# Projection stage: order of the value weight loads, release of each half, and a later place for the products for sums of squares

## What was changed

The four loads of a `v` entry come in the order of quarters 2, 3, 0, 1, and the product takes the buffer that belongs to its k-tiles. A buffer with quarter 2 or 3 is released by product t = 3 of its entry, one with quarter 0 or 1 by t = 7 as before. TensorE holds the last step for the sum of squares that a slot brings and issues it at its next call of `form`, which is the next slot of the entry, or the start of the next entry.

```diff
@@ projection_plan
             e['w'] = list(range(len(loads), len(loads) + 4))
-            loads += [('v', (m, q), i) for q in range(4)]
+            loads += [('v', (m, q), i) for q in (2, 3, 0, 1)]
@@ pe
     def pe(e, w):
+        held = []
+
         def form(steps):
-            for P, s in steps:
-                if s >= 16:
-                    continue
+            new = [x for x in steps if x[1] < 16]
+            now = held + new[:-1]
+            held[:] = new[-1:]
+            for P, s in now:
                 w.wait_ge(*cst_set.when(0))
                 w.wait_ge(*squared.when(P, s))
@@ pe, entries of kind v
-                            wi = u['w'][k // 4]
+                            wi = u['w'][(k // 4 + 2) % 4]
@@ pool, issue
                 if n >= 6:
-                    k0, _, i0 = loads[n - 6]
+                    k0, q0, i0 = loads[n - 6]
                     if k0 == 'f':
                         w.wait_ge(*product.when(i0, 1, 1))
                     elif k0 == 'v':
                         w.wait_ge(*combined.when(entries[i0]['comb'] + 3))
-                        w.wait_ge(*product.when(i0, 7))
+                        w.wait_ge(*product.when(i0, 3 if q0[1] >= 2 else 7))
```

## The program it belongs to

```python
h = rmsnorm(x, g_mix)              # (4, 4096, 2048)
z = h @ w_in                       # 2048 x 9216: q | k | v | fourier | gates
q, k, v, f, gate_a, gate_f = split(z)
branch_a = (rmsnorm(diff_attention(rope(q), rope(k), v), g_subln) * (1 - lambda_init)) @ w_attn_branch
branch_f = real(fft2(f)) @ w_four_branch
x = x + (sigmoid(gate_a) * branch_a + sigmoid(gate_f) * branch_f) @ w_out
x = x + (silu(rmsnorm(x, g_ffn) @ w_gate) * (rmsnorm(x, g_ffn) @ w_up)) @ w_down
out = rmsnorm(x, g_final)
```

## Baseline

| what | value |
|---|---|
| time, three runs | 5001.86, 5507.67 (median), 5781.43 us |
| time of the profiled execution | 5002.32 us |
| its span, slowest core (core 4) | 5000.8 us |
| spans of the 8 cores | 4983.5 to 5000.8 us |
| mean granted TensorE clock, 8 cores | 0.969 to 0.972 |
| TensorE matmul busy | 4638.8 us (93%) |
| VectorE busy | 2408.1 us (48%) |
| ScalarE busy | 1570.6 us (31%) |

### Its profile

How to read it: one execution, slowest core, us unless ns; L and a number is a source line. 1 busy time by engine, 2 the same in 40 slices (tenths; PEclk the granted TensorE clock), 3 DMA queues, 4 the chain that set the end, 5 groups by cost and what they waited for, 6 DMA issues and landing times.

```text
span 5000.8 us, 65423 instructions; the slowest of 8 cores (4983.5 to 5000.8 us)
## 1 busy us (share of the span) xinstructions
PE 4638.8 (93%) x20864; PEld 2048.2 (41%) x20864; DVE 2408.1 (48%) x3940; ACT 1570.6 (31%) x2610; POOL 315.6 (6%) x536
## 2 busy tenths in 40 slices
PE   5889988877888999999999999979999999999997
PEld 1333333333333444444444444434444444444443
DVE  3965333221452344545545564466664227776212
ACT  3112232211111588888888401111111001111000
POOL 0000000000000000000000000000000000000000
PEclk9999999988899999999999999989999999999998
DMA  8865443445683301101101257954555666766445
GB/s 204 171 134 116 100 106 97 93 114 128 145 181 81 99 5 41 41 6 41 41 7 43 55 114 190 240 122 85 88 90 104 157 163 122 132 130 109 92 99 133
DMA packets 241612, 527.54 MB, mean 105 GB/s; under 512 B 24833, under 2 KB 100609, under 8 KB 239746
## 3 DMA queue, kind: packets, MB, share of 16 engines
q0 software_dynamic: 69696, 249.59, 30.1%
q1 hardware_dynamic: 115522, 223.43, 14.4%
q10 hardware_dynamic: 56064, 50.35, 3.2%
HBM read 680.55 MB, written 92.28 MB: 155 GB/s over the span
## 4 chain that ended last, share of the span: by engine, by line
PE 83%; DVE 6%; DMA 5%; issue 3%; ACT 2%; SPq 1%; ACTq 0%; DVEq 0%; POOL 0%; POOLq 0%
PE ps L1420 21%; PE ps L1442 12%; PE ps L981 12%; PE ps L359 12%; PE ps L399 7%; PE ps L944 7%; PE ps L1376 3%; PE ps L1396 3%; DMA b_w<-w_v 2%; PE ps L955 2%; PE ps L925 1%; DMA e_x<-xT 1%; PE ps L1388 1%; PE ps L377 1%; DVE b_c L606 1%
## 5 line engine op out<-in xcount | busy, mean ns | idle before, releaser
L1041 ACT ACTIVATE c_p<-ps 128x512 bf16<-128x512 f32 x1536 | 885.0, 597 | 147.7 <-PE ps L944 80.9
L981 PE MATMUL ps<-c_p,c_v 128*128 128x512 bf16 x3072 | 914.4, 379 | 0.0
L1420 PE MATMUL ps<-e_h,e_c 128*128 128x512 bf16 x3520 | 774.1, 379 | 0.0
L359 PE MATMUL ps<-b_h,b_c 128*128 128x512 bf16 x2720 | 636.2, 393 | 66.0 <-ACT b_tx L520 59.9
L1442 PE MATMUL ps<-e_a,e_w 128*128 128x512 bf16 x2816 | 608.1, 379 | 0.0
L944 PE MATMUL ps<-c_q,c_k 128*128 128x512 bf16 x1536 | 582.3, 379 | 15.6 <-ACT c_p L1041 15.6
L1420 PEld LDWEIGHTS ps<-e_h,e_c 128*128 128x128 bf16 x3520 | 344.5, 98 | 415.7 <-issue 0.6
L1126 DVE TENSOR_TENSOR c_gs<-c_p 128x1024 bf16<-128x1024 bf16 x384 | 266.5, 694 | 491.1 <-ACT c_p L1041 490.2
L981 PEld LDWEIGHTS ps<-c_p,c_v 128*128 128x128 bf16 x3072 | 300.4, 98 | 354.0 <-issue 1.6
L359 PEld LDWEIGHTS ps<-b_h,b_c 128*128 128x128 bf16 x2720 | 272.3, 101 | 417.0 <-issue 120.1
L1442 PEld LDWEIGHTS ps<-e_a,e_w 128*128 128x128 bf16 x2816 | 275.5, 98 | 332.3
(11 more groups left out here) (145 smaller groups left out, 4028.0 us busy)
## 6 DMA issues: line engine op xcount, KB each, us to landing
e_w<-w_gu POOLq DMA_DIRECT2D x176, 512.0 KB, 7.5
b_x<-xT SPq DMA_DIRECT2D x110, 512.0 KB, 5.6
b_w<-w_z POOLq DMA_DIRECT2D x100, 512.0 KB, 8.8
e_w<-w_dn POOLq DMA_DIRECT2D x64, 512.0 KB, 6.9
b_w<-w_v POOLq DMA_DIRECT2D x48, 512.0 KB, 9.3
e_w<-w_o POOLq DMA_DIRECT2D x32, 512.0 KB, 8.0
e_x<-xT SPq DMA_DIRECT2D x64, 256.0 KB, 8.1
x_scr<-e_x SPq DMA_DIRECT2D x64, 256.0 KB, 7.6
```

Source lines behind the costliest of these rows:

```text
L359: ins = e.matmul(pb[use % 6][:], lhsT=lhs(k), rhs=hop[HOP[P]][:, c, k, :], start=first and k == 0, stop=k == 7, skip_group_check=True)
L981: ins = e.matmul(pacc[c][j][:], lhsT=vh[h % 2][:, kc, j * 128:(j + 1) * 128], rhs=pT[:, i % 8, :], start=kc == 0, stop=kc == 31, skip_grou ...
L1041: e.activation(out=pT[:, i % 8, :], in_=psc[i % 3][:], func=AF.Exp, scale=scale).then_inc(*exped.mark(i))
L1420: ins = e.matmul(bank((hf, ff, b))[:], lhsT=lhs[:, k, :], rhs=h_ops[:, c, k, :], start=first and k == 0, stop=k == 7, skip_group_check=True)
```

## Measured

Faster: a run takes 3.2% less time than it did.

The changed kernel is faster: the ratio of its time to the time before is 0.9675, with a 95% interval from 0.9618 to 0.9732. The runs that are compared took 4828.12, 4830.97, 4837.82 and 4858.46 us, beside 5001.86 and 5000.91 us before; on 5001 us the ratio gives 4839 us. The 5507.67 and 5781.43 us in the table of before, and one of 5139.43 us after, belong to executions that are some per cent longer, at a lower clock on the cores of one die or of both, and no comparison here uses such executions. The profiled execution took 4828.12 us, its slowest core (core 3) 4826.6 us, the eight cores 4813.5 to 4826.6 us at a mean granted clock of 0.981 to 0.983 (before: 0.969 to 0.972). TensorE was busy for 4587.8 us, 51 us less than before with the same 20864 matmuls; VectorE (2408.6 us) and ScalarE (1571.6 us) did what they did.

What follows compares the result with a forecast made beforehand. TensorE was taken as the engine to feed in the projections, idling for weight sums and squares. Values 105 us and squares 35 us make 140 us off 5002; with 5 us lost to shared DMA engines, 4867 us, range 4825 to 4925.

Steps and rivals of the forecast that it cites:

- The value loads: Nine passages from values to values and one to the Fourier entry: earlier loads gain about 10.5 us each, 105 us.
- The squares: Units with squares: of 54.4 us of waits in 32 steps, 35 us go; six steps in slot 3 keep 17 us.
- Contention: Next block's input loads share the DMA engines with the values, which need the same bytes in less time: 5 us lost.
- The strongest way to the other side: Busier stretch: transfers limit, lower clock granted, over half the values' gain given back; about 4930 us, within 2% (chance 0.13).

## Afterwards

### Why the time came out as it did

The main cause of the 174 us: each value entry used to wait about 8 us for two weight loads that could only be issued once the entry before it had ended. A value entry is eight products of 16 matmuls; the first four use the upper half of its weights, the last four the lower half. Loading the upper half first and releasing it after the fourth product (t = 3) starts the two loads half an entry (14 us) earlier, behind the products of the lower half. With this alone the profiled span fell by 109 us, and from the first to the last value product the kernel took 519.0 us in place of 630.9 (in the mean of the eight cores 514.3 in place of 629.2). With the new order but no early release it took 5005 us, and with the early release but the old order 5000 us, beside 5002 to 5008 us before: no gain either way. The second cause is the later place of the products for sums of squares, each of which waits for ScalarE to square a tile of x and is now issued one slot later, when that is done: alone it brought the kernel to a ratio of 0.9891, and the first value product from 956.0 to 898.9 us.

The prediction was 4867 us, 135 us less than the profiled execution before; measured were 174 us in the traces, and 4839 us by the ratio. Direction and mechanism were right and the time lay in the range; the gain was forecast too small, by 39 us in the traces and by 28 us by the ratio. By its terms:

- **The value loads, 105 us: right, somewhat low.** It counted ten passages at 10.5 us each (nine from a value entry to the next, one from values to the Fourier entry), and did not count one, from the Fourier entry to values, since the buffers there are released by the Fourier products. Six entries now take 27.9 us each, where the prediction had 27.8 as the floor, and the place that it did not count still shows its wait of 9.1 us. The stretch gave 116 us, and 112 with the loads alone. The prediction had held back a little in case the lower clock would not come back everywhere; in the value stretch it went from 0.87 to 0.98.
- **The squares, 35 us: the step that failed.** A unit, a pair of column groups, has four places (slots) where a product for a sum of squares can stand. The waits themselves were read rightly: 54.4 us in 32 steps, of which six steps in the last slot of a unit are not moved, so 37.8 us went and 16.6 us stayed (54.4 less the predicted 17 is 37; the prediction wrote 35 without saying why). But the stretch up to the first value product became 57 us shorter, and 54.6 us in the mean of the eight cores. Of the 57, 54 lie in the units with squares, and the 16 us beyond the waits are matmuls that had run at the lower clock behind a stall; about 3 us came off before them, for a cause that stays open. The prediction priced a lower clock behind the stalls of the values and priced none behind those of the squares, though the trace of the kernel before showed it: granted 0.84 to 0.91 between 500 and 560 us, where each stall was 2.8 to 2.9 us, and 1.00 between 560 and 620 us, where all were about 0.9 us. It had taken its price for a late step, 2.9 us, from two units of the kernel before that start 15.45 us apart; that was a place where the clock had not fallen, and the next unit starts 17.14 us later. The last six stalls show the same when they go: with them held one slot further the stretch lost another 27.1 us for 16.6 us of waits, at a clock of 1.00 throughout.
- **Contention, 5 us taken off: nothing was lost.** The input loads of the next block share the DMA engines with the weights. The DMA share in the nine value entries rose from 0.51 to 0.71, one load took 13.2 us on the chain, and between two value entries TensorE stopped for one only once, for 0.56 us, since each load has half an entry to land.
- **The strongest way to the other side, a lower granted clock in the busier stretch, did not occur.** In the nine value entries the granted clock went up, from 0.87 to 0.98, as the waits went.

What the clock does behind a stall is best seen in a timeline of the kernel before. TensorE after one stall for squares (start, us, what, idle ahead):

```profile
516.57 0.59 PE L338 MATMUL ps<-b_sq,b_on 128*128 128x512 bf16 x2 [2.79 <-ACT b_sq L448]
517.00 7.03 PE L359 MATMUL ps<-b_h,b_c 128*128 128x512 bf16 x24
523.87 3.62 PE L359 MATMUL ps<-b_h,b_w 128*128 128x512 bf16 x16
```

Sixteen matmuls take 3.62 us and eight take 1.89, so 24 should take about 5.4 us (each group's figure counts its last matmul in full); they took 7.03 us, that is 1.7 us on top of the stall of 2.79 us. Of the 32 stalls of the kernel before, 14 were as long as this one (2.8 to 3.3 us) and 18 took 0.6 to 0.9 us; eight of the long ones went with the change and six, those of the last slot, stayed. Eight times 1.7 us are 14 of the 16 us. That the idle time itself does it, and not what the engine waited for, was shown on the long waits of the values, not on those of the squares: with the gap filled by 34 throw-away matmuls eight of the matmuls behind it took 1.89 us in place of 3.55, while the load ahead of them was no shorter than before (9.74 us, and 8.90).

The Trainium skill tells of such waits in the page "TensorE: Matmul & The Clock Gate", section "HAM oscillation — how this bites in real kernels": in its example the wait for the next slice of an operand lets the engine fall back to its lower clock, so that the next tile starts slow. This case's trace agrees with that, with a granted clock of 0.70 in the 10 us that hold the end of such a wait and the products behind it. In the page's example a tile's matmuls are shorter than the wait; here the 28 us of an entry are longer than its wait of 8 us, and the clock fell all the same.

### What to carry to other kernels

When a ring of buffers is filled in order, ask for the data that is used up first first, and release each buffer at its own last use; here either without the other was worth nothing, and both together 112 us of 631. When a short product depends on another engine's step of the same slot, issue it a slot later, where its input is long there. And price a stall of TensorE by its idle time and the slower matmuls behind it: the squares' 38 us of waits were worth 54 us, and the row of the granted clock told so beforehand.

### What the runs showed of the hardware

A stall well under the 8 us of the weight waits was enough to cost clock: after stalls of 2.8 to 3.3 us the windows showed 0.84 to 0.93, and behind one of 2.79 us 24 matmuls took 7.03 us in place of 5.4; after stalls of 0.6 to 0.9 us alone the windows read 1.00. It was not so after each: behind one of 2.77 us that ended at 894 us of the kernel before, the window read 1.00 and 16 matmuls took the usual 3.62 us. In one place two shorter stalls close together cost it too: in the kernel with the gap filled, the first passage has stalls of 1.85 and 2.15 us with four matmuls between them, and eight matmuls behind took 3.49 us, while behind 1.44 and 1.76 us at the next passage they took 1.89 us. And busy neighbours did not lower the clock: in that kernel VectorE was busy for 10.79 of 11 us and the DMA engines at 0.99 at one passage, and eight matmuls took 1.89 us at a granted clock of 1.00; at the same passage without the filling, with VectorE at 9.79 of 10 us and the DMA at 1.00, the clock read 0.82 and eight matmuls took 2.62 us.
